# One layer of a hybrid decoder: numbering four tiles' expert slots a step earlier, and scattering one tile's rows only after the last tile's have landed

## The chip, the cores and the metric

One core of one Trainium2 chip runs the whole layer as one program. The metric is the device time of one execution in microseconds; lower is better. A median over three runs is given, and one execution was taken with the hardware profiler. The engines are TensorE (PE; its weight loads are PEld), VectorE (DVE), ScalarE (ACT), GpSimd (POOL) and SyncE (SP), each of which works through a list of its own, and DMA queues that SP and POOL issue to.

## The reference, cut to what matters

The layer has three parts: a token mixer, a cross-attention into 256 memory tokens, and a grouped mixture of experts. Cross-attention output is added to the scaled stream and normalized; the normalized rows are routed to 2 of 16 experts.

```python
xa = memory_cross_attention(x, mem, xa_wq[l], xa_wk[l], xa_wv[l], xa_wo[l])
x = layer_norm(DEEPNORM_ALPHA * x + xa, ln_xa_g[l], ln_xa_b[l])
ffn = grouped_moe(x, router_w, router_bias, expert_w_gate[l], expert_w_up[l], expert_w_down[l])
...
def grouped_moe(x, router_w, router_bias, w_gate, w_up, w_down):
    scores = jax.nn.sigmoid((t @ router_w).astype(jnp.float32))
    biased = (scores + router_bias.astype(jnp.float32)).reshape(-1, N_GROUPS, EXPERTS_PER_GROUP)
    group_score = jnp.sum(lax.top_k(biased, TOP_K)[0], axis=-1)
    sel_group = jnp.argmax(group_score, axis=-1)
    ...
    for e in range(N_EXPERTS):
        h = jax.nn.silu(t @ w_gate[e]) * (t @ w_up[e])
        y = y + combine[:, e:e + 1] * (h @ w_down[e])
```

There are 1024 positions of width 1024, in eight tiles of 128 rows, numbered 0 to 7.

## The kernel before, in words

The program is a row of blocks, each with one hand-written list of work per engine; inside a block engines wait for one another by semaphores alone, and at the end of a block they meet before the next one starts. The change lies in the block `cross_attend`; behind it comes `experts`.

In `cross_attend` each tile goes through a loop step. TensorE turns the tile, makes queries, scores, values and output sums (`outputs(t)`, into the banks `x_acc`); VectorE adds the residual and takes the statistics (`residual(t)`, L1604 to L1609); GpSimd makes the reciprocal root of the variance from them (L1788 and L1789, called `rstd(t)` here), and VectorE normalizes (`norm(t)`, L1615 and L1616, two steps behind). TensorE turns the normalized tile (`turn_x2`, L1403) and makes its router logits (`logits`, L1414), and ScalarE their exponentials (`negated`, L1539, tile `neg_exp`).

The routing is done in three batches of tiles, 0 to 3, 4 and 5, 6 and 7. Per batch VectorE ranks the experts (`rank_experts`, from L1634) and picks two per row (`choose`), TensorE counts by small matmuls how many rows above want the same expert (`place`, L1426 and L1429), and VectorE turns the counts into slot numbers (`number`, L1665 to L1678). An expert has 176 slots. GpSimd then writes each tile's rows of 1044 floats into a slot table in DRAM, by two indirect DMAs a tile, one for each of the two experts (`scatter`, L1770; semaphore `rows_scattered`, 16 a DMA). For expert 0 alone, TensorE gathers the rows itself (`first_rows`, L1456), and ScalarE copies them into `xgT` (L1586), so that the expert block can start without the table.

In `experts`, SyncE waits for all 16 scatters and fetches the rows of experts 1 and 0 (L1892); TensorE starts with gate and up matmuls of expert 0 (L2016) from `xgT`.

Of the kernel before, what the change touches and what calls it, by code (L numbers as in the profile page):

```python
# [17 lines left out]
NT = S // P  # L18
# [77 lines left out]
def over(ap, shape):  # L96
    return ap.broadcast_to(shape)
# [1134 lines left out]
def cross_attend(nc, k):  # L1232
# [73 lines left out]
    with nc.psum_tensor("x_tps", [P, 2, 512], f32) as tps, nc.psum_tensor("x_qps", [P, 512], f32) as qps, \  # L1306
# [26 lines left out]
        def _(pe):  # L1333
# [43 lines left out]
            def turn_probs(t):  # L1377
                pe.wait_ge(scaled, t + 1)
                pe.wait_ge(x_lo, t + 2 if t + 1 < NT else NT)
                for j in range(2 * XH):  # L1380
                    last = pe.transpose(tps[:, j // 4, (j % 4) * P:(j % 4 + 1) * P],
                                        prob[:, j // 2, (j % 2) * P:(j % 2 + 1) * P], ident)
                last.then_inc(p_t, 1)
# [33 lines left out]
            def place(n):  # L1417
                lo, hi = BATCHES[n]
                pe.wait_ge(chosen, n + 1)
                if n == 0:  # L1420
                    pe.wait_ge(consts_made, 3)
                    pe.wait_ge(exps, XH * NT)
                else:
                    pe.wait_ge(taken, NT)
                o = place_ps[n]
                last = pe.matmul(o, tri[:], sel_b[:, lo:hi, :].rearrange("p t e -> p (t e)"), start=True, stop=(hi == 1))  # L1426
                for t in range(hi - 1):
                    first = max(t + 1, lo)
                    last = pe.matmul(o[:, NE * (first - lo):NE * (hi - lo)], ones[:],  # L1429
                                     over(sel_b[:, t:t + 1, :], [P, hi - first, NE]), start=False, stop=(t == hi - 2))  # L1430
                last.then_inc(placed, 1)

            def outputs(t, heads=range(XH)):
                pe.wait_ge(o_lo, t + 1)
                if t == 0:
                    pe.wait_ge(w_lo, XH)
                    pe.wait_ge(v_taken, 2)
                if t:
                    pe.wait_ge(taken, t)
                for s in heads:  # L1440
                    for j in range(2):
                        o, c = acc[:, j, :], slice(512 * j, 512 * j + 512)
                        pe.matmul(o, ohi[:, s, :], k.xwo_hi[:, s, c], start=(s == 0), stop=False)
                        pe.matmul(o, ohi[:, s, :], k.xwo_lo[:, s, c], start=False, stop=False)
                        last = pe.matmul(o, olo[:, s, :], k.xwo_hi[:, s, c], start=False, stop=(s == XH - 1))
                if heads[-1] == XH - 1:
                    last.then_inc(summed, 1)
# [22 lines left out]
            for t in range(NT):  # L1470
                queries(t, range(4))
                if t:
                    turn_probs(t - 1)
                queries(t, range(4, KD))
                if t:
                    values(t - 1)
                if t == 0:
                    memory_values(1, range(0, 1))
                turn_queries(t)
                if t == 0:  # L1480
                    memory_values(1, range(1, 2))
                elif t < 3:
                    turn(t + 1)
                else:
                    turn_x2(t - 3)
                scores(t)
                if t >= 3:
                    logits(t - 3)
                if t == 0 or 3 <= t < NT - 1:
                    turn(t + 1)  # L1490
                if t == 0:
                    memory_values(1, range(2, KD))
                if t:
                    outputs(t - 1, range(XH if t < NT - 1 else XH - 1))
            turn_probs(NT - 1)
            outputs(NT - 2, range(XH - 1, XH))
            turn_x2(NT - 3)
            values(NT - 1)
            place(0)
            logits(NT - 3)  # L1500
            outputs(NT - 1)
            turn_x2(NT - 2)
# [86 lines left out]
        def _(dve):  # L1589
# [112 lines left out]
            for t in range(NT + 1):  # L1702
                if t == NT - 1:
                    rank_experts(0)
                if t:
                    dve.wait_ge(o_hi, t)
                    dve.tensor_tensor(olo[:].rearrange(flat), ops[:], ohi[:].rearrange(flat).bitcast(f32), ALU.subtract)\
                       .then_inc(o_lo, 1)
                if t == NT - 1:
                    choose(0)  # L1710
                if t < NT:
                    dve.wait_ge(scored, t + 1)
                    for j in range(2):
                        last = dve.tensor_reduce(nmx[:, 2 * j:2 * j + 2], sps[:, j, :].rearrange("p (h m) -> p h m", m=MEM), AX.X, ALU.max, negate=True)
                    last.then_inc(maxed, 1)
                if t + 1 < NT:
                    x_rest(t + 1)
                if t < NT:
                    dve.wait_ge(exps, XH * (t + 1))
                    link(dve.reciprocal(rinv[:], rsum[:]))  # L1720
                    dve.tensor_tensor(prob[:], prob[:], over(rinv[:, :, None], [P, XH, MEM]), ALU.mult).then_inc(scaled, 1)
                if t >= 2:
                    norm(t - 2)
                if t == 0:
                    take_values(1)
                    dve.memset(beats[:], 0.0)
                    link(dve.memset(gbeats[:], 0.0))
                    for s in range(XH):
                        dve.wait_ge(w_hi, s + 1)
                        dve.tensor_tensor(k.xwo_lo[:, s, :], rawo[:, s, :], k.xwo_hi[:, s, :].bitcast(f32), ALU.subtract).then_inc(w_lo, 1)  # L1730
                if t == NT:
                    number(0)
                    rank_experts(1)
                if t:
                    residual(t - 1)
# [16 lines left out]
        @block.gpsimd  # L1752
        def _(pool):
            chain = [0]

            def link(ins):
                chain[0] += 1
                ins.then_inc(pool_chain, 1)
                pool.wait_ge(pool_chain, chain[0])

            def scatter(n, tiles):
                pool.wait_ge(slots_made, n + 1)
                pool.wait_ge(weights_made, n + 1)
                if tiles[0] == 0:
                    pool.wait_ge(consts_made, 5)
                    pool.wait_ge(k.rows_zeroed, 16 * 2 * (SLOTS // P))
                for t in tiles:
                    pool.wait_ge(x2_made, t + 1)
                    for j in range(2):
                        pool.indirect_dma_start(k.xs_dram, bass.IndirectOffsetOnAxis(ap=k.slot[:, t, j:j + 1], axis=0), x1[:, t, :], None,  # L1770
                                                bounds_check=SLOTS - 1, oob_is_err=False).then_inc(k.rows_scattered, 16)

            imprecise = dict(allow_small_or_imprecise_dtypes=True)
            pool.memset(ones[:], 1.0).then_inc(consts_made, 1)
            pool.tensor_copy(tri[:], cst[:, C_TRI:C_TRI + P]).then_inc(consts_made, 1)
            pool.iota(base[:], [[CAP, NG], [NG * CAP, EG]], base=0, channel_multiplier=0, **imprecise).then_inc(consts_made, 1)
            pool.iota(x1[:, :, R_LOW + 1], [[P, NT]], base=-NOWHERE, channel_multiplier=1, **imprecise).then_inc(consts_made, 1)
            pool.memset(x1[:, :, R_LOW + 2:ROW], 0.0).then_inc(consts_made, 1)
            pool.iota(first_ids[:], [[1, CAP]], base=1, channel_multiplier=0, **imprecise).then_inc(consts_made, 1)
            link(pool.memset(half[:], -0.5))  # L1780
            pool.wait_ge(mix_var, 1)
            link(pool.tensor_scalar(mix_mv[:, 1:2], mix_mv[:, 1:2], EPS, None, ALU.add))
            pool.tensor_tensor(mix_rs[:], mix_mv[:, 1:2], half[:], ALU.pow).then_inc(mix_rstd, 1)
            for t in range(NT):
                if t == NT - 1:
                    scatter(0, [0])
                pool.wait_ge(var_ready, t + 1)
                link(pool.tensor_scalar(mv[:, t % 2, 1:2], mv[:, t % 2, 1:2], EPS, None, ALU.add))  # L1788
                pool.tensor_tensor(rs[:, t % 2:t % 2 + 1], mv[:, t % 2, 1:2], half[:], ALU.pow).then_inc(rstd_ready, 1)  # L1789
            scatter(0, [1, 2, 3])  # L1790
            scatter(1, [4, 5])
            scatter(2, [6, 7])

# [709 lines left out]
```

## Time and profile before

| | us |
|---|---|
| median of 3 runs | 958.38 |
| lowest and highest run | 955.35, 960.75 |
| the profiled execution by itself | 959.69 |
| span in its profile | 957.8 |
| TensorE busy | 925.9 |
| VectorE busy | 612.2 |
| ScalarE busy | 351.3 |
| GpSimd busy | 204.8 |

All times in the rows are counted from the start of the span. Engines work side by side, so the busy times do not add up; TensorE is busy 97% of the span by its records. The stretch that matters is about 640 to 700 us, the last tiles of `cross_attend` and the start of `experts`.

### The profile page before, as it was taken

The numbers are of one execution on the slowest core, as the hardware profiler recorded it, in microseconds if no ns is written. First come the engines' busy times: TensorE is split into PE (matmuls) and PEld (weight loads), VectorE is DVE, ScalarE is ACT, GpSimd is POOL, SyncE is SP. The second block draws the span as 40 slices with busy tenths as digits, with TensorE's granted clock in tenths as the row PEclk, the third lists the DMA queues.
The fourth block names the chain that finished last, engine by engine and source line by source line (L and its number), as shares of the span: only waits on it lengthen the run. The fifth ranks groups of instructions, "written<-read, shape, count | busy, mean of one in ns | idle before, by whom it ended". The sixth has DMA issues, their size and how long they took to land. (4 is left out here: it accounts for less than half of the span.)

```text
span 957.8 us, 15521 instructions
## 1 busy us (share of the span) xinstructions
PE 925.9 (97%) x5595; PEld 793.6 (83%) x5595; DVE 612.2 (64%) x1326; ACT 351.3 (37%) x737; POOL 204.8 (21%) x267
## 2 busy tenths in 40 slices
PE   7999999999999999999999999999699999999995
PEld 6899888787768888888867888889698989898984
DVE  6744341488677776645675454487445588888876
ACT  6133031354575555400024333431133244444442
POOL 0013100121161120012220000004200144444444
PEclk9999999999999999999999999999799999999998
DMA  9122001000699600710105000044678888989972
GB/s 309 69 89 88 1 18 50 1 1 1 216 414 411 243 23 13 255 64 1 67 32 207 6 1 1 1 176 166 229 265 300 292 311 306 332 326 337 338 273 100
DMA packets 54993, 151.64 MB, mean 158 GB/s; under 512 B 8720, under 2 KB 16144, under 8 KB 54928
## 3 DMA queue, kind: packets, MB, share of 16 engines
q1 hardware_dynamic: 47632, 133.82, 39.0%
q0 software_dynamic: 7296, 16.95, 4.7%
q8 instruction: 41, 0.67, 0.3%
q14 instruction: 24, 0.20, 0.1%
HBM read 107.62 MB, written 52.03 MB: 167 GB/s over the span
## 5 line engine op out<-in xcount | busy, mean ns | idle before, releaser
L2016 PE MATMUL h_ps<-xgT,e_gate_up 128*128 128x176 f32 x1024 | 157.1, 315 | 2.6 <-DVEq L2167 2.6
L2016 PEld LDWEIGHTS h_ps<-xgT,e_gate_up 128*128 128x128 f32 x1024 | 155.6, 192 | 4.4 <-issue 2.9
L270 PE MATMUL unit_ps<-whi,xhi 128*128 128x512 f32 (+1 forms) x256 | 98.1, 383 | 6.1 <-DVE wlo L308 6.1
L272 PE MATMUL unit_ps<-whi,xlo 128*128 128x512 f32 (+1 forms) x256 | 97.8, 382 | 0.0
L271 PE MATMUL unit_ps<-wlo,xhi 128*128 128x512 f32 (+1 forms) x256 | 97.7, 382 | 0.0
L270 PEld LDWEIGHTS unit_ps<-whi,xhi 128*128 128x128 f32 x256 | 48.6, 190 | 13.7 <-DVE xlo L352 6.1
L271 PEld LDWEIGHTS unit_ps<-wlo,xhi 128*128 128x128 f32 x256 | 48.6, 190 | 7.7
L272 PEld LDWEIGHTS unit_ps<-whi,xlo 128*128 128x128 f32 x256 | 48.5, 189 | 7.7
L2205 DVE SCALAR_TENSOR_TENSOR z<-y_ps,slot_weight,x_rows 128x512 f32<-128x512 f32 (+1 forms) x48 | 34.9, 750 | 23.9 <-PE y_ps L2029 23.5
L2119 ACT ACTIVATE ln_junk<-z,z_neg_mean 128x1024 f32<-128x1024 f32 (+1 forms) x24 | 27.6, 1149 | 45.5 <-issue 22.5
L1046 PE MATMUL t_ps<-constants,prob 128*128 128x128 f32 x288 | 41.2, 279 | 0.6 <-DVE prob_T L1194 0.4
L1063 PEld LDWEIGHTS o_ps<-prob_T,mla_v 128*64 128x64 f32 x576 | 30.8, 136 | 12.9 <-DVE prob_T L1194 8.9
L1063 PE MATMUL o_ps<-prob_T,mla_v 128*64 128x128 f32 x576 | 38.5, 278 | 3.0 <-DVE prob_T L1194 2.4
L2130 DVE TENSOR_TENSOR e_dn_lo<-e_down_raw,e_dn_hi 128x512 fp32r<-128x512 f32 x64 | 39.8, 678 | 0.8 <-ACT e_dn_hi L2092 0.8
L1194 DVE COPY prob_T<-t_ps 128x512 f32<-128x512 f32 (+3 forms) x48 | 29.7, 619 | 14.0 <-PE t_ps L1046 13.9
L1116 ACT ACTIVATE prob_T<-t_ps 128x128 f32<-128x128 f32 (+3 forms) x48 | 20.9, 436 | 47.1 <-PE t_ps L1046 47.1
L2092 ACT ACTIVATE e_dn_hi<-e_down_raw 128x512 fp32r<-128x512 f32 x64 | 35.1, 627 | 6.5 <-DVE ln_tmp L2175 4.6
L1046 PEld LDWEIGHTS t_ps<-constants,prob 128*128 128x128 f32 x288 | 31.4, 141 | 6.9 <-issue 5.4
L2146 DVE SCALAR_TENSOR_TENSOR ln_out<-ln_tmp,z_rstd,ln_b 128x1024 f32<-128x1024 f32 (+1 forms) x24 | 30.7, 1278 | 9.7 <-POOL z_rstd L1964 9.7
L862 ACT ACTIVATE mixT_hi<-s_ps 128x1024 fp32r<-128x1024 f32 x8 | 8.2, 1028 | 69.7 <-DVE s_ps L882 68.4
L1185 DVE TENSOR_REDUCE neg_max<-s_ps 128x1 f32<-128x640 f32 (+3 forms) x32 | 32.8, 1025 | 1.2
L1788 POOL TENSOR_SCALAR ln_mv<-ln_mv 128x1 f32<-128x1 f32 x8 | 1.8, 230 | 146.8 <-DVE ln_mv L1609 146.8
(379 smaller groups left out, 2223.9 us busy)
## 6 DMA issues: line engine op xcount, KB each, us to landing
e_gate_up<-w_gu SPq DMA_DIRECT2D x16, 2048.0 KB
e_down_raw<-w_dn SPq DMA_DIRECT2D x16, 1024.0 KB, 5.2
slot_rows<-zeros SPq DMA_DIRECT2D x22, 522.0 KB, 6.2
slot_sums<-zeros SPq DMA_DIRECT2D x22, 512.0 KB, 6.3
x_rows<-slot_rows SPq DMA_DIRECT2D x16, 522.0 KB, 6.0
slot_sums<-z SPq DMA_DIRECT2D x16, 512.0 KB, 6.4
wraw<-w_in SPq DMA_DIRECT2D x24, 256.0 KB, 4.5
xraw<-xT SPq DMA_DIRECT2D x16, 256.0 KB, 5.0
```

What stands on the lines that cost most here:

```text
L270: pe.matmul(o, hi, whi[:, s, 0:w], start=(s == 0), stop=False)
L271: pe.matmul(o, hi, wlo[:, s, 0:w], start=False, stop=False)
L272: last = pe.matmul(o, lo, whi[:, s, 0:w], start=False, stop=(s == KD - 1))
L1046: last = pe.transpose(tps[:, j, m * P:(m + 1) * P], prob[:, u % 2, j, m * P:(m + 1) * P], ident)
L1063: last = pe.matmul(ops[r, i % 2, (h // 2) * P:(h // 2 + 1) * P], k.v[:, m, h * MV:(h + 1) * MV], src, start=(m == 0), stop=(m == i))
L1185: dve.tensor_reduce(nmx[:, u % 2, 0:1], s[:, 0:(i + 1) * P], AX.X, ALU.max, negate=True).then_inc(max_ready, 1)
L1194: dve.tensor_copy(probT[:, v % 2, 0, 0:(z - a) * P], tps[:, 0, 0:(z - a) * P]).then_inc(pT_copied, 1)
L2016: end = pe.matmul(hps[:, m, gu * CAP:(gu + 1) * CAP], gate_up[:, b, s, w], xT[:, s, :], start=(s == 0), stop=(s == KD - 1))
L2092: act.activation(dn_hi[:, b, s, :], dn_raw[:, s, :], ACT.Copy).then_inc(dn_hi_done, 1)
L2130: dve.tensor_tensor(dn_lo[:, b, s, :], dn_raw[:, s, :], dn_hi[:, b, s, :].bitcast(f32), ALU.subtract).then_inc(dn_lo_done, 1)
L2146: dve.scalar_tensor_tensor(o[c][:], tmp[c][:], rs[r, c:c + 1], b_[r, :], ALU.mult, ALU.add).then_inc(out_made, 1)
L2205: dve.scalar_tensor_tensor(z[c][:, 512 * j:512 * j + 512], sums, wgt[r, b, c:c + 1], rest, ALU.mult, ALU.add, accum_out=out)\
```

## The change

Three things move, and one wait is added. TensorE's `place(0)` is issued ahead of the turn of the last tile's probabilities instead of behind its values. VectorE's `number(0)` is done in loop step 7, behind `norm(5)`, instead of in step 8 ahead of the second ranking. GpSimd issues the scatters of tiles 0 to 3 together ahead of the last `rstd`; before it issued tile 0's there and those of tiles 1 to 3 behind it. And GpSimd issues a tile's two scatters only when all the scatters of the tiles in front of it have landed.

```diff
@@ TensorE
+            place(0)
             turn_probs(NT - 1)
             outputs(NT - 2, range(XH - 1, XH))
             turn_x2(NT - 3)
             values(NT - 1)
-            place(0)
             logits(NT - 3)
@@ VectorE
-                if t >= 2:
+                if t == NT - 1:
+                    norm(t - 2)
+                    number(0)
+                elif t >= 2:
                     norm(t - 2)
...
                 if t == NT:
-                    number(0)
                     rank_experts(1)
@@ GpSimd, scatter(n, tiles)
                 for t in tiles:
                     pool.wait_ge(x2_made, t + 1)
+                    if t:
+                        pool.wait_ge(k.rows_scattered, 16 * 2 * t)
@@ GpSimd
             for t in range(NT):
                 if t == NT - 1:
-                    scatter(0, [0])
+                    scatter(0, range(4))
                 pool.wait_ge(var_ready, t + 1)
...
-            scatter(0, [1, 2, 3])
             scatter(1, [4, 5])
             scatter(2, [6, 7])
```

GpSimd's list at the end of `cross_attend`, before: the two instructions of `rstd(6)` end with the first row, and L1770 is the scatter.

```order
L1789 TENSOR_TENSOR ln_rs<-ln_mv,ln_half 128x1
L1770 DMA slot_rows<-x_72,slots 2816x1044 x2
L1788 TENSOR_SCALAR ln_mv<-ln_mv 128x1
L1789 TENSOR_TENSOR ln_rs<-ln_mv,ln_half 128x1
L1770 DMA slot_rows<-x_72,slots 2816x1044 x14
L1308 UNCONDITIONAL_BRANCH
```

The same place in the changed kernel, where the scatter is L1774 and `rstd` L1792 and L1793; L1308 is the end of the block in both.

```order
L1793 TENSOR_TENSOR ln_rs<-ln_mv,ln_half 128x1
L1774 DMA slot_rows<-x_72,slots 2816x1044 x8
L1792 TENSOR_SCALAR ln_mv<-ln_mv 128x1
L1793 TENSOR_TENSOR ln_rs<-ln_mv,ln_half 128x1
L1774 DMA slot_rows<-x_72,slots 2816x1044 x8
L1308 UNCONDITIONAL_BRANCH
```

Six scatters have moved ahead of `rstd(7)`.

VectorE's list in the same place, of the change against before (`norm(5)` is in the first two rows, L1604 to L1609 is `residual(6)`, L1707 is the olo step of the last tile, L1665 and L1666 begin `number(0)`).

```order
 L1615 SCALAR_TENSOR_TENSOR ln_tmp<-x_72,ln_mv,ln_g 128x1024
 L1616 SCALAR_TENSOR_TENSOR x_72<-ln_tmp,ln_rs,ln_b 128x1024
-L1604 SCALAR_TENSOR_TENSOR x_72<-x_72,x_acc 128x1024
-L1607 BN_STATS ln_st<-x_72 128x6 x2
-L1609 BN_AGGR ln_mv<-ln_st 128x2
-L1707 TENSOR_TENSOR xoT_lo<-x_ops,xoT_hi 128x512
-L1615 SCALAR_TENSOR_TENSOR ln_tmp<-x_72,ln_mv,ln_g 128x1024
-L1616 SCALAR_TENSOR_TENSOR x_72<-ln_tmp,ln_rs,ln_b 128x1024
 L1665 SCALAR_TENSOR_TENSOR fits<-x_sps,selected 128x64
 L1666 TENSOR_TENSOR slot_val<-x_sps,expert_base 128x64
```

`residual(6)`, the olo step and `norm(6)` now stand behind `number(0)` instead of ahead of it.

## Rows read from the trace of the kernel before

**Rows 1.** The page's first line.

```profile
span 957.8 us, 15521 instructions
```

**Rows 2.** Timeline of VectorE, 640 to 690 us: start, duration, instruction, idle time before it.

```profile
644.51 1.22 DVE L1604 SCALAR_TENSOR_TENSOR x<-x,x_acc 128x1024 f32<-128x1024 f32 x1 [0.33 <-PE x_acc L1445]
...
651.02 0.22 DVE L1665 SCALAR_TENSOR_TENSOR fits<-x_sps,selected 128x64 f32<-128x64 f32 x1
...
653.62 0.17 DVE L1678 TENSOR_SCALAR x<-slots 128x4 f32<-128x4 int32 x1
...
661.42 1.28 DVE L1615 SCALAR_TENSOR_TENSOR ln_tmp<-x,ln_mv,ln_g 128x1024 f32<-128x1024 f32 x1
...
664.05 0.19 DVE L1665 SCALAR_TENSOR_TENSOR fits<-x_acc,selected 128x32 f32<-128x32 f32 x1
...
680.96 0.16 DVE L1678 TENSOR_SCALAR x<-slots 128x2 f32<-128x2 int32 x1
```

**Rows 3.** Timeline of TensorE, 655 to 690 us.

```profile
664.62 1.04 PE L1403 MATMUL x_tps<-constants,x 128*128 128x128 f32 x8
...
667.89 1.85 PE L1414 MATMUL x_qps<-router_w,x2T 128*128 128x16 f32 x16
...
678.19 0.21 PE L1426 MATMUL x_acc<-selected_b,up_to 128*128 128x32 bf16 x1 [4.77 <-DVE selected_b L1652]
...
689.68 0.63 PE L2016 MATMUL h_ps<-xgT,e_gate_up 128*128 128x176 f32 x1 [2.63 <-DVEq L2167]
```

**Rows 4.** Timeline of ScalarE, 640 to 700 us.

```profile
673.95 0.18 ACT L1539 ACTIVATE neg_exp<-x_qps 128x16 f32<-128x16 f32 x1 [7.23 <-remote]
...
687.09 0.46 ACT L1586 ACTIVATE xgT<-x_acc 128x352 f32<-128x352 f32 x1
```

**Rows 5.** Windows: length, engines' busy times (PE first), granted clock, DMA share, GB/s.

```profile
680.50:682.75 2.25, 2.25 (x10) 2.25 (x9) 1.58 (x8) 0.00 (x0) 0.83 (x1) 0.50 0.00 0
682.75:684.00 1.25, 1.25 (x10) 1.25 (x9) 0.00 (x0) 0.00 (x0) 0.95 (x2) 0.99 0.28 110
691.00:693.00 2.00, 2.00 (x8) 2.00 (x8) 1.07 (x3) 0.86 (x2) 0.00 (x0) 0.50 0.80 213
```

**Rows 6.** Timeline of GpSimd, 640 to 700 us.

```profile
647.38 0.22 POOL L1788 TENSOR_SCALAR ln_mv<-ln_mv 128x1 f32<-128x1 f32 x1 [17.33 <-DVE ln_mv L1609]
647.69 0.57 POOL L1789 TENSOR_TENSOR ln_rs<-ln_mv,ln_half 128x1 f32<-128x1 f32 x1
654.76 1.24 POOL L1770 DMA_INDIRECT slot_rows<-x,slots  x1 [6.50 <-DVE x L1678]
656.30 0.97 POOL L1770 DMA_INDIRECT slot_rows<-x,slots  x1 [0.30 <-issue]
659.34 0.28 POOL L1788 TENSOR_SCALAR ln_mv<-ln_mv 128x1 f32<-128x1 f32 x1 [2.06 <-DVE ln_mv L1609]
...
660.52 1.10 POOL L1770 DMA_INDIRECT slot_rows<-x,slots  x1 [0.24 <-issue]
...
681.92 1.17 POOL L1770 DMA_INDIRECT slot_rows<-x,slots  x1 [8.20 <-DVE x L1678]
...
685.93 0.96 POOL L1770 DMA_INDIRECT slot_rows<-x,slots  x1 [0.30 <-issue]
```

**Rows 7.** SyncE's waits, 686 to 696 us: total, times, longest.

```profile
SPq L1308 <- PEq L1308: 55.3, 1, 55.3
```

**Rows 8.** Windows around the first tile's scatters, columns as in group 5.

```profile
654.76:656.50 1.74, 1.74 (x15) 1.58 (x12) 1.57 (x10) 1.02 (x1) 1.44 (x2) 1.00 0.00 0
656.50:659.25 2.75, 2.75 (x23) 2.72 (x23) 2.68 (x6) 0.18 (x1) 0.78 (x1) 1.00 0.92 378
659.25:659.50 0.25, 0.25 (x4) 0.25 (x3) 0.25 (x5) 0.00 (x0) 0.16 (x1) 1.00 0.31 117
```

**Rows 9.** A window at the end of the last scatter.

```profile
689.25:689.50 0.25, 0.00 (x0) 0.00 (x0) 0.00 (x0) 0.00 (x0) 0.22 (x2) 1.00 0.58 234
```

**Rows 10.** Timeline of SyncE, 643 to 700 us.

```profile
690.19 1.75 SPq L1892 DMA_DIRECT2D x_rows<-slot_rows  x4
```

## Prediction

> **What bounds the kernel now.** The span is 957.8 us [rows 1]; the stretch to read is the end of the cross-attention block, about 640 to 700 us, where four of the five engines stop and start again. I read the timelines of VectorE, GpSimd, TensorE and ScalarE there, then the windows for the DMA share and the granted clock, then SyncE's waits.
>
> The chain that ends last in this stretch runs over the last tile: `norm(7)` on VectorE starts at 661.42 and is over at 664.05 [rows 2]; TensorE turns that tile at 664.62 and ends its router logits at 669.74 (667.89 + 1.85) [rows 3]; ScalarE's `neg_exp` of them starts only at 673.95, 4.2 us after the last matmul that it needs, released by something that the profile calls remote [rows 4]; VectorE then ranks and chooses, TensorE has meanwhile run dry, sits idle 4.77 us and places the last two tiles at 678.19 [rows 3]. After that idle time the granted clock is 0.50, and it is 0.99 again only from 682.75 [rows 5]. VectorE ends the last slots at 681.12 [rows 2], GpSimd issues the last scatter at 685.93 and has issued it at 686.89 [rows 6], ScalarE's last copy of `xgT` ends at 687.55 [rows 4], and TensorE's first expert matmul starts at 689.68 [rows 3].
>
> Between the blocks the engines meet: SyncE waits 55.3 us at the block's end and is freed there together with TensorE's sequencer [rows 7]. So the expert block cannot start before the last engine has come to the end of its list. Before, ScalarE (687.55) was last and GpSimd (686.89) 0.7 us ahead of it: GpSimd's list has almost no slack.
>
> **The change, part by part.** Nothing is added or dropped but seven waits of GpSimd; instructions and DMAs are the same.
>
> *`number(0)` earlier on VectorE.* It takes 2.77 us (651.02 to 653.79) [rows 2]. Ahead of it now is `norm(5)`, which ends at 644.18 (`residual(6)` started at 644.51 after 0.33 idle) [rows 2], so it ends at 646.9 and `residual(6)` starts 2.4 us later. The olo step and with it TensorE's `outputs(7)` come about 1.5 us later; after it the old place of `number(0)` is empty and VectorE has caught up. What hides the 1.5 us is a longer idle time of TensorE further on (below); were that gone, the change would cost 1.5 us here.
>
> *`place(0)` earlier on TensorE.* Four short matmuls pass `turn_probs(7)`; the masks that they need were chosen long before. Some 0.1 to 0.3 us, paid back where they stood. Nothing in the sum.
>
> *Eight scatters ahead of the last `rstd`, each tile waiting for the landing of the one before.* This is the term that decides. On GpSimd the reciprocal root of tile 7 now stands behind the scatters of tiles 0 to 3; `norm(7)` waits for it, and behind `norm(7)` are `number(1)`, the turn of tile 7, its logits and the last placing. Let p be the time from one tile's first issue to the next one's.
>
> First issue: `rstd(6)` started 2.87 us after `residual(6)` (644.51 to 647.38), took 0.88, and a scatter behind a `rstd` begins 0.24 later [rows 2, 6]: 646.9 + 2.87 + 0.88 + 0.24 = 650.9 us, instead of 654.76.
>
> p: the scatter of tile 0 stood alone in the trace. Its first issue starts at 654.76, the second at 656.30 [rows 6]; the transfers run from 656.50 and end in the quarter from 659.25, about 659.33 [rows 8]. So 4.6 us is the least. The most: the very last tile's data ends near 689.40 and SyncE, which waits for that same semaphore, starts its fetch at 690.19, 0.8 later [rows 9, 10]: 4.6 + 0.8 = 5.4. I take 5.2, near the upper end, as SyncE's row sees the semaphore itself. From a release to GpSimd's next issue it was 0.80 and 0.98 us (681.12 to 681.92, 653.79 to 654.76) [rows 2, 6]; I take 0.8. So **p = 6.0**, bounds 5.4 and 6.4.
>
> By the Trainium skill, "DMA: Bandwidth & Descriptors", section on the anatomy of one DMA on the SWDGE path, one DMA costs a fixed 2.0 us, mostly the wait for the receipt of the last write, plus its bytes over 436 GB/s; for 128 rows of 1044 floats I estimate 3.2 us by that page, which with the second issue 1.54 us behind the first and the 0.8 makes p about 5.6, and the time would come out at 968.4 by the steps below. The windows of this trace put the landing a little later, and the sum goes by them.
>
> The steps behind it, with p = 6.0:
> - Tile 3's second issue is over at 650.9 + 3p + 2.2 (two issues of 0.96 and 0.30 between them [rows 6]) = 671.1; `rstd(7)` is then ready 1.0 later, at 672.1 (0.1 to start and the 0.88 again). Its input is there at 659.3, as before [rows 6], so all of this is waiting.
> - `norm(7)` starts at 672.2 instead of 661.42 and is over 2.63 later: 674.9.
> - From there to the last slots it was 17.1 us (664.05 to 681.12 [rows 2]). Taken off: 0.6 in which TensorE was still busy at 664.05, and the 4.2 of the remote wait, since that fell into the time of the dense scatters (670 to 674) and these are spread now. Added: 2.3, because TensorE idles near 9 us ahead of the turn and runs the first 4.6 us at 0.50 (as it did from 678.19 to 682.75, where the window ahead shows 0.50 [rows 3, 5]), which stands for 2.3 us of work. The place matmuls then find TensorE busy and the clock full. 17.1 - 0.6 - 4.2 + 2.3 = 14.6: slots of the last tiles at 689.5.
> - Tile 6 is issued 0.8 later, at 690.3. Tile 5 does not hold it longer: the second slots are ready by 677.6 at the latest (674.9 and the 2.77 of the larger `number(0)`), tile 4 goes at 678.4, tile 5 at 684.4 and lands at 689.6. Tile 7 follows p later, at 696.3, and is issued at 698.5. In short, GpSimd's list ends at 674.5 + 4p.
> - TensorE places the last tiles at 686.5 (2.94 ahead of the slots, as 678.18 was of 681.12) and is through 6.6 later (8.9 from 678.19 to 687.09, less 2.3 at full clock), near 693.1; ScalarE near 693.6 [rows 2 to 4]. GpSimd is last by 4.9 us. TensorE's first expert matmul came 2.13 after the last engine [rows 3, 4]: 700.6 instead of 689.68, **+10.9**.
> - TensorE then has idled 7 us instead of 2.63; half clock for 4.6 us instead of the 3.3 from 689.68 to 693, up to which it was still 0.50 [rows 3, 5]: **+0.6**.
> - The rows of the experts are fetched when tile 7 has landed, 696.3 + 5.2 = 701.5, 11.3 later than at 690.19 [rows 10]; before, they were not what TensorE waited for, and 0.4 more is inside that. Behind it the expert steps are the same.
>
> Sum: **+11.5 us**. The profiled execution took 959.69 us by itself, 1.3 above the median of the runs shown (958.38). 959.69 + 11.5 = 971.2 on the profiled one, 969.9 on the median; I say **970**. With the bounds of p: 5.4 gives GpSimd's end at 696.1 and +9.1, 6.4 gives about 700.4 (tile 6 then waits for tile 5's landing) and +13.4: 967.5 to 971.8.
>
> **The rivals.**
> - *The remote wait has nothing to do with the scatters.* Then it comes again behind the later logits: +4.2 on the same path, 974. For it: the profile does not name its cause. Against: the matmuls were over, ScalarE had nothing else to do, and the wait lies in the densest stretch of scatters. 0.10.
> - *GpSimd's late end holds nobody.* If the engines did not meet, TensorE would start behind ScalarE's copies at 693.6 + 2.1 = 695.7, +6.0, and with the clock 965. Against: SyncE's wait at the block's end [rows 7]. 0.07.
> - *A landing costs little beyond the transfers.* 2.8 us of data [rows 8] and 0.8 make p = 3.6; GpSimd's list would end at 688.9, 1.3 behind ScalarE's old end, with the clock +1.9: 960, no change that can be told. Against: issue and transfer of a tile lie one behind the other, 1.74 us pass before the first byte [rows 6, 8]. 0.08.
> - *The other side: the spread scatters win.* With p of 2 us or less `rstd(7)` is ready by 660.3, as before; the remote wait (4.2) and the half clock behind it (2.3) are gone, `outputs(7)` gives 1.5 back, which is 5.0 earlier on TensorE, and GpSimd's last pair leaves 4.4 of it: 954. It decides at p = 3.3, where GpSimd's list ends at 687.6 as ScalarE's did. In the trace of before nothing lands that fast; only a path that I have not seen could hide it. 0.05.
>
> **How the numbers follow.** The forecast (GpSimd held by landings, remote wait gone) has 0.70 and its own range of 967 to 973. The range that holds 8 in 10 reaches to the remote wait's rival above and to the third engine's below: 964.5 to 975.5. A measurement of this kernel tells about 0.5%, 4.8 us, from no change (its runs lie between 955.35 and 960.75). Faster by more: 0.05; within: 0.08; slower by more: 0.87.
>
> **What the next profile would show.** Right: eight scatters in pairs about 6 us apart from 651 on, GpSimd's last `rstd` of the block near 671, VectorE idle some 10 us ahead of `norm(7)`, TensorE idle near 9 us ahead of the turn of tile 7 with the clock at 0.50 behind it, no long wait before the last `neg_exp`, the first expert matmul near 700.6. Wrong: pairs under 4 us apart, or expert matmuls that start while GpSimd still scatters.

## Result, and the profile after

The changed kernel took 970.57 us, median of 3 runs (967.67 to 971.56), against 958.38: the ratio is 1.0112, with an interval of 1.0091 to 1.0133. It is slower by 12.2 us, and outside of the 0.5% that a measurement of this kernel can tell. The profiled execution took 970.57 us by itself, 10.9 more than the one of before; the span grew by 11.0. Among the runs behind all that follows, one execution of the kernel with the waits alone (1351.97 us) and one of the kernel with the early numbering alone (3311.95 us) fell into a slow state, and both are left out of the medians.

The page's first line of the kernel after, against [rows 1]:

```profile
span 968.8 us, 15527 instructions
```

The timeline of GpSimd in the kernel after (start, duration, engine, line, operation, idle time before it and what ended it), against [rows 6]. L1774 is the scatter, two issues a tile; L1793 is the second half of `rstd(7)`; L1931 belongs to the next block.

```profile
651.62 1.92 POOL L1774 DMA_INDIRECT slot_rows<-x,slots  x1 [0.51 <-issue]
...
660.05 0.97 POOL L1774 DMA_INDIRECT slot_rows<-x,slots  x1 [5.23 <-DMA slot_rows<-x,slots]
...
666.06 0.97 POOL L1774 DMA_INDIRECT slot_rows<-x,slots  x1 [3.78 <-issue]
...
671.74 0.96 POOL L1774 DMA_INDIRECT slot_rows<-x,slots  x1 [3.43 <-DMA slot_rows<-x,slots]
...
674.35 0.58 POOL L1793 TENSOR_TENSOR ln_rs<-ln_mv,ln_half 128x1 f32<-128x1 f32 x1
680.55 1.09 POOL L1774 DMA_INDIRECT slot_rows<-x,slots  x1 [5.62 <-DVE x L1678]
...
686.69 0.96 POOL L1774 DMA_INDIRECT slot_rows<-x,slots  x1 [3.78 <-DMA slot_rows<-x,slots]
...
692.62 0.96 POOL L1774 DMA_INDIRECT slot_rows<-x,slots  x1 [3.70 <-DMA slot_rows<-x,slots]
...
698.45 0.96 POOL L1774 DMA_INDIRECT slot_rows<-x,slots  x1 [3.61 <-DMA slot_rows<-x,slots]
699.72 0.96 POOL L1774 DMA_INDIRECT slot_rows<-x,slots  x1 [0.30 <-issue]
700.69 0.33 POOL L1931 IOTA slot_number<- 128x32 f32 x1
```

First issues of a tile stand 8.43, 6.01 and 5.68 us apart ahead of `rstd(7)`, and 6.14, 5.93 and 5.83 behind it. Before, the ten issues of tiles 1 to 5 followed one another with 0.3 us between them, and so did the last four. `rstd(7)` is ready at 674.93 (674.35 + 0.58); before, it was ready 0.24 ahead of the issue at 660.52, at 660.28 [rows 6].

VectorE after, against [rows 2]: the last of `number(0)`, the first half of `norm(7)`, and the last slots.

```profile
647.30 0.16 DVE L1678 TENSOR_SCALAR x<-slots 128x4 f32<-128x4 int32 x1
...
674.96 1.28 DVE L1615 SCALAR_TENSOR_TENSOR ln_tmp<-x,ln_mv,ln_g 128x1024 f32<-128x1024 f32 x1 [13.30 <-POOL ln_rs L1793]
...
691.25 0.16 DVE L1678 TENSOR_SCALAR x<-slots 128x2 f32<-128x2 int32 x1
```

TensorE after, against [rows 3]: the turn of tile 7, its router logits, the placing of the last two tiles, the first expert matmuls.

```profile
677.62 1.97 PE L1403 MATMUL x_tps<-constants,x 128*128 128x128 f32 x8 [10.88 <-DVE x L1616]
...
682.35 1.85 PE L1414 MATMUL x_qps<-router_w,x2T 128*128 128x16 f32 x16
...
688.48 0.19 PE L1426 MATMUL x_acc<-selected_b,up_to 128*128 128x32 bf16 x1 [0.60 <-DVE selected_b L1652]
...
700.50 11.72 PE L2019 MATMUL h_ps<-xgT,e_gate_up 128*128 128x176 f32 x64 [4.98 <-DVEq L2170]
```

ScalarE after, against [rows 4]: `neg_exp` of the last two tiles, and the last copy of `xgT`.

```profile
684.24 0.18 ACT L1539 ACTIVATE neg_exp<-x_qps 128x16 f32<-128x16 f32 x1 [3.59 <-PE x_qps L1414]
...
695.56 0.47 ACT L1586 ACTIVATE xgT<-x_acc 128x352 f32<-128x352 f32 x1
```

VectorE sits idle 13.30 us for `rstd(7)` alone, and TensorE 10.88 us for `norm(7)`. Behind that the tail is shorter than before: the logits end at 684.20 (682.35 + 1.85) and `neg_exp` starts 0.04 later, where 4.2 us passed before; the placing waits 0.60 us instead of 4.77 [rows 3]. TensorE's first expert matmul starts at 700.50, 10.8 us later than before. The row gives L2170 on VectorE's queue as what released it: that is an entry at the head of VectorE's list for the expert block, which VectorE comes to only when the engines have met. In the windows, TensorE's granted clock after its long idle time, against [rows 5] (columns: window, its length, busy time and instructions of each engine, granted clock as a share of 2.4 GHz, DMA share, GB/s):

```profile
674.00:677.62 3.62, 0.00 (x0) 0.00 (x1) 2.59 (x3) 0.00 (x0) 0.84 (x2) 0.50 0.52 213
677.62:682.00 4.38, 4.38 (x22) 4.38 (x23) 1.91 (x12) 1.02 (x1) 1.15 (x2) 0.67 0.00 0
682.00:683.50 1.50, 1.50 (x16) 1.50 (x14) 0.00 (x0) 0.00 (x0) 0.91 (x1) 1.00 0.87 356
```

It is granted 0.50, the level of 1.2 GHz, at the end of the idle time, a mean of 0.67 over the first 4.38 us of work, and the whole 2.4 GHz by 682.

### The profile page after: what moved, and what is told of

It reads as the page before. It is cut to its first block and busy times, and to the rows that moved or that the text cites. A ratio compares the mean times of both kernels' runs of the same rounds, so it can differ in the third digit from the quotient of the medians.

```text
span 968.8 us, 15527 instructions
## 1 busy us (share of the span) xinstructions
PE 926.7 (96%) x5595; PEld 793.5 (82%) x5595; DVE 611.8 (63%) x1326; ACT 351.1 (36%) x737; POOL 204.6 (21%) x267
## 5 line engine op out<-in xcount | busy, mean ns | idle before, releaser
L1194 DVE COPY prob_T<-t_ps 128x512 f32<-128x512 f32 (+3 forms) x48 | 29.7, 619 | 14.0 <-PE t_ps L1046 13.9
L1792 POOL TENSOR_SCALAR ln_mv<-ln_mv 128x1 f32<-128x1 f32 x8 | 1.8, 229 | 147.1 <-DVE ln_mv L1609 147.1
```

Source lines behind the costliest of these rows:

```text
L1194: dve.tensor_copy(probT[:, v % 2, 0, 0:(z - a) * P], tps[:, 0, 0:(z - a) * P]).then_inc(pT_copied, 1)
```

## Experiments

Each time is a median, beside the kernel before on the same chip; the ratio, with an interval of 95%, is that of the runs and not of the two medians. `rstd(7)` means the time at which it is ready, "first expert matmul" that of TensorE.

| kernel | us | before, us | ratio (interval) | `rstd(7)` | first expert matmul |
|---|---|---|---|---|---|
| no landing waits (after without them) | 954.91 | 959.18 | 0.9960 (0.9946 to 0.9974) | 663.18 | 685.25 |
| landing waits alone (on before) | 968.38 | 959.18 | 1.0107 (1.0084 to 1.0131) | 660.16 | 698.05 |
| early numbering alone (on before) | 961.18 | 959.18 | 1.0020 (1.0007 to 1.0033) | 661.46 | 691.74 |
| waits ahead of tiles 1 to 3 (after) | 966.84 | 958.89 | 1.0084 (1.0066 to 1.0102) | 674.59 | 697.58 |
| waits ahead of tiles 4 to 7 (after) | 959.96 | 958.89 | 1.0006 (0.9996 to 1.0016) | 663.12 | 688.18 |
| waits ahead of tiles 2, 4, 6 (after) | 960.13 | 959.68 | 1.0008 (0.9997 to 1.0019) | 669.23 | 690.84 |
| waits ahead of tiles 1 to 3 (before) | 958.73 | 959.68 | 0.9996 (0.9987 to 1.0005) | 660.68 | 687.96 |
| short rows (on before) | 958.77 | 959.68 | 0.9993 (0.9984 to 1.0003) | 659.98 | 688.71 |
| three tiles early, no waits | 953.92 | 959.68 | 0.9941 (0.9927 to 0.9954) | 660.71 | 683.28 |

The kernel before was also taken again with the profiler by itself:

> The kernel before, profiled once more. If the 4.2 us between the last logits of tile 7 and ScalarE's neg_exp belong to the dense scatters, the wait is there again at about the same size (3 to 5 us), since nothing of the scatters has changed; if it was one execution's accident, neg_exp follows the logits within 0.1 us and TensorE reaches the experts near 683 to 685 instead of 689.7.

It took 959.7 us. The late `neg_exp` of [rows 4] is there again: the logits end at 670.41 (668.56 + 1.85 on TensorE) and `neg_exp` starts at 674.51, so the gap belongs to the kernel and not to one execution.

### Are the waits the whole cost?

The changed kernel without its seven waits, everything else kept:

```diff
                     pool.wait_ge(x2_made, t + 1)
-                    if t:
-                        pool.wait_ge(k.rows_scattered, 16 * 2 * t)
```

> The changed kernel without the waits for landings; the early numbering and all eight scatters ahead of the last rstd stay. Theory (the landing waits are the cost): eight issues end near 662.4, the last rstd is ready near 663.4 instead of 674.9, norm(7) ends near 666, and the kernel loses all of the 12 us: 954 to 961, the lower end if the remote wait does not come back, the upper if it does. Rival (a rstd behind eight scatters is enough, or the early numbering costs): 966 to 971.

954.91 us, 4.3 below before. So the three moves gain together, and the waits cost about 16.5 us (12.2 + 4.3). Eight scatters in a row need 10.8 us (651.40 to 662.23) and put `norm(7)` off by 1.8 us (663.22, against 661.42). The late `neg_exp` is in this trace too, but at the other logits; ScalarE, both rows:

```profile
663.69 0.18 ACT L1539 ACTIVATE neg_exp<-x_qps 128x16 f32<-128x16 f32 x1 [5.46 <-remote]
...
671.53 0.18 ACT L1539 ACTIVATE neg_exp<-x_qps 128x16 f32<-128x16 f32 x1 [3.06 <-PE x_qps L1414]
```

The logits of tile 6 end at 660.24, and their `neg_exp`, with the remote release, starts 3.4 us later, where it holds nothing up; those of tile 7 end at 671.49 and are taken up at once.

The waits alone, on the kernel before:

```diff
                     pool.wait_ge(x2_made, t + 1)
+                    if t:
+                        pool.wait_ge(k.rows_scattered, 16 * 2 * t)
```

> The kernel before with the landing waits alone: the last rstd stands behind one tile's scatters as before and is not late. Theory (GpSimd must be at the end of its list before any engine starts the experts): tiles 1 to 7 go 5.9 us apart from about 660.8, tile 7 at 696, the engines meet near 696.5, first expert matmul near 698.3, 966 to 969, although norm(7) is on time and the last neg_exp comes without the remote wait, near 670. Rival (only the late rstd costs, GpSimd's late end holds nobody): 952 to 955.

968.38 us, 9.2 above before. Here `rstd(7)` stands ahead of tile 1's scatter and is on time (660.16), the last `neg_exp` is on time too (logits to 669.63, `neg_exp` at 669.67), and ScalarE's last copy of `xgT` ends at 681.57. That profit is worth nothing, as GpSimd begins its last issue only 15.7 us later: its last two issues, and TensorE's first expert matmuls, of this kernel:

```profile
696.01 0.97 POOL L1772 DMA_INDIRECT slot_rows<-x,slots  x1 [3.54 <-DMA slot_rows<-x,slots]
697.28 0.97 POOL L1772 DMA_INDIRECT slot_rows<-x,slots  x1 [0.30 <-issue]
```

```profile
698.05 12.22 PE L2018 MATMUL h_ps<-xgT,e_gate_up 128*128 128x176 f32 x64 [16.98 <-DVEq L2169]
```

TensorE sat idle 16.98 us, to 0.77 us behind the start of GpSimd's last issue, for an engine whose results expert 0 does not need. That GpSimd's late end holds nobody, which would have put this kernel at 952 to 955, is refuted.

The numbering alone, with tile 0's scatter ahead of `rstd(7)` and tiles 1 to 3 behind it, as before:

```diff
+            place(0)
             turn_probs(NT - 1)
...
-            place(0)
...
+                if t == NT - 1:
+                    norm(t - 2)
+                    number(0)
...
-                    number(0)
```

> Only place(0) and number(0) earlier, tile 0's scatters ahead of the last rstd and tiles 1 to 3 behind it as before, no landing waits. Theory (the early numbering costs TensorE some 1.5 to 2 us that the wait of the last tile no longer hides): 958 to 961. Rival (the early numbering is what costs): 966 to 971.

961.18 us, 2.0 above before and 0.2 above the expected range. The turn of tile 7 comes at 667.60 instead of 664.62, and the last `neg_exp` is late again (676.62 for logits that end at 672.72). The prediction had named 1.5 us for this, hidden under TensorE's idle time ahead of the turn; here that idle time is missing, and it costs 2.0.

### Which of the waits cost?

The changed kernel with the waits ahead of tiles 1 to 3 only, which stand ahead of `rstd(7)`, and with those ahead of tiles 4 to 7 only, which stand behind it:

```diff
-                    if t:
+                    if 1 <= t <= 3:
                         pool.wait_ge(k.rows_scattered, 16 * 2 * t)
```

> The changed kernel with landing waits ahead of tiles 1 to 3 only, those that stand ahead of the last rstd. If the late rstd (674.9) is the greater part, nothing behind it comes sooner than the last slots at 691.4 allow: four issues from 692, engines meet near 696, first expert matmul near 698, 965 to 969. If it is the waits behind the rstd that count, the first expert matmul comes near 691 and the kernel is 958 to 962.

```diff
-                    if t:
+                    if t >= 4:
                         pool.wait_ge(k.rows_scattered, 16 * 2 * t)
```

> The changed kernel with landing waits ahead of tiles 4 to 7 only. The last rstd is ready near 663, as without waits; tile 4 goes near 669 and then one tile each 5.9, tile 7 near 686.6, the engines meet near 687 and the first expert matmul comes near 688.7. If the late rstd is the greater part of the loss: 956 to 960. If the waits behind it are: 965 or more.

966.84 and 959.96 us, which is 8.0 and 1.1 above before, and 12.2 and 5.3 above the kernel without waits. Both lie where they were expected, and together (17.5) they are 1 us more than the seven waits cost. With the first three waits alone, TensorE's rows are nearly those of the kernel after:

```profile
677.29 1.97 PE L1403 MATMUL x_tps<-constants,x 128*128 128x128 f32 x8 [10.75 <-DVE x L1616]
...
688.13 0.19 PE L1426 MATMUL x_acc<-selected_b,up_to 128*128 128x32 bf16 x1 [0.60 <-DVE selected_b L1652]
...
697.58 11.29 PE L2019 MATMUL h_ps<-xgT,e_gate_up 128*128 128x176 f32 x64 [2.41 <-issue]
```

TensorE is held 10.75 us ahead of the turn of tile 7, as `norm(7)` is late, and its chain carries that to the end; GpSimd is not last any more, and the wait ahead of the expert matmuls is down to 2.41. With the last four waits alone, `rstd(7)` and the turn are early, and GpSimd is last again; its last issue, and TensorE's first expert matmuls:

```profile
687.41 0.97 POOL L1774 DMA_INDIRECT slot_rows<-x,slots  x1 [0.30 <-issue]
```

```profile
688.18 12.34 PE L2019 MATMUL h_ps<-xgT,e_gate_up 128*128 128x176 f32 x64 [5.12 <-DVEq L2170]
```

Half the waits, in the kernel after:

```diff
-                    if t:
+                    if t and t % 2 == 0:
                         pool.wait_ge(k.rows_scattered, 16 * 2 * t)
```

> The changed kernel with a landing wait only ahead of every second tile (2, 4 and 6), so that two tiles are in flight. Theory (what costs is how late GpSimd comes to the last rstd and to the end of its list): three landings instead of seven, the last rstd ready near 666 instead of 674.9, first expert matmul near 688 to 689, 956 to 960. Rival (any wait for a landing in that list costs as much as seven): 966 or more.

960.13 us, just above what was expected. Tile 2 waits until 663.51, `rstd(7)` is ready at 669.23, and the first expert matmul starts at 690.84 where 688 to 689 was expected. The waits ahead of tiles 4 and 6 had been met when GpSimd came to them (both were released by VectorE's slots). So one wait ahead of `rstd(7)` costs all that the rest of the change gains.

### Can the late `neg_exp` be had without the cost?

Before shows `neg_exp` late by 4.2 us, in a row of ten issues. The kernel before with waits only where they stand behind `rstd(7)` and ahead of those logits:

```diff
                     pool.wait_ge(x2_made, t + 1)
+                    if 1 <= t <= 3:
+                        pool.wait_ge(k.rows_scattered, 16 * 2 * t)
```

> The kernel before with landing waits for tiles 1 to 3 alone. Theory: they end near 675, while GpSimd has nothing else to do before the last tiles' slots at 677, so its list ends near 685 and holds nobody; the scatters are sparse when the last logits end near 669.7, the remote wait is gone and the first expert matmul comes near 685: 953 to 956. Rival (the waits cost wherever they stand): 962 to 966.

958.73 us: neither the gain of 953 to 956 nor the loss of 962 to 966. The mechanism worked (logits to 670.14, `neg_exp` at 670.18), but tile 3 was issued only at 675.01, and ten issues in a row behind it lasted to 687.40. This row held back other signals of TensorE instead. Its last two gatherings end at 680.87 and 681.48; ScalarE, which copies them into `xgT` within 0.1 us of their end in the kernel before, took them 2.8 and 3.7 us late:

```profile
683.69 0.46 ACT L1586 ACTIVATE xgT<-x_ops 128x352 f32<-128x352 f32 x1 [1.70 <-remote]
685.14 0.46 ACT L1586 ACTIVATE xgT<-x_acc 128x352 f32<-128x352 f32 x1 [0.99 <-remote]
```

TensorE's row and SyncE's fetch of the experts' rows:

```profile
687.96 12.57 PE L2018 MATMUL h_ps<-xgT,e_gate_up 128*128 128x176 f32 x64 [6.48 <-issue]
```

```profile
692.31 1.75 SPq L1894 DMA_DIRECT2D x_rows<-slot_rows  x4
```

The first expert matmul is 1.7 us earlier than before, but the 64 matmuls take 12.57 us behind 6.48 us of idle time (11.42 before, from 689.68 to 701.10), and the rows are fetched 2.1 us later than at 690.19 [rows 10]. Expert 1's first matmul is 0.6 us earlier than before (706.70, against 707.26): most of the gain was given back in the next block.

Whether the gap comes from the bytes in flight or from the issuing: the kernel before, with the rows of tiles 1 to 5 cut to 64 floats and sent to another table, so that the experts' sums lack these tiles:

```diff
+                        table, row = (k.short_dram, x1[:, t, 0:64]) if 1 <= t <= 5 else (k.xs_dram, x1[:, t, :])
-                        pool.indirect_dma_start(k.xs_dram, bass.IndirectOffsetOnAxis(ap=k.slot[:, t, j:j + 1], axis=0), x1[:, t, :], None,
+                        pool.indirect_dma_start(table, bass.IndirectOffsetOnAxis(ap=k.slot[:, t, j:j + 1], axis=0), row, None,
```

> The kernel before with tiles 1 to 5 scattered as rows of 64 floats into another table: as many issues at the same places, a sixteenth of the bytes; those tiles' rows are left out of the experts. If the 4.2 us before the last neg_exp come from the transfers, neg_exp follows the logits within 0.1 us and the kernel is 953 to 956; if they come from GpSimd's issuing, the wait of about 4 us stays and it is 957 to 960.

958.77 us. The last of the ten issues in a row, and the last `neg_exp`:

```profile
672.53 0.97 POOL L1771 DMA_INDIRECT short_rows<-x,slots  x1 [0.30 <-issue]
```

```profile
673.58 0.18 ACT L1539 ACTIVATE neg_exp<-x_qps 128x16 f32<-128x16 f32 x1 [7.12 <-remote]
```

The logits end at 669.47, `neg_exp` starts 4.1 us later, with a sixteenth of the bytes. So it goes with the number of issues, or of the rows that they write, and not with the bytes.

### A version that beats both

No waits; `number(0)` behind the olo step of tile 7, so that `residual(6)` and that step are not put off; tiles 0 to 2 ahead of `rstd(7)`, tile 3 behind it:

```diff
+                if t == NT:
+                    number(0)
                 if t >= 2:
...
-                    scatter(0, [0])
+                    scatter(0, [0, 1, 2])
...
-            scatter(0, [1, 2, 3])
+            scatter(0, [3])
```

> No landing waits; number(0) behind the last tile's olo step instead of ahead of residual(6), tiles 0 to 2 scattered ahead of the last rstd and tile 3 behind it. Theory: TensorE's outputs(7) is on time again (1.5 us), the last rstd is ready near 661 instead of 663, and no scatters are dense when the last logits end: 952 to 954, a little faster than the kernel without landing waits (954.9). Rival (the early numbering gives all of the gain): 956 to 959.

953.92 us, median of five runs (952.20 to 954.12), 5.8 below before: the ratio is 0.9941 (0.9927 to 0.9954). The late `neg_exp` now falls on tile 6, where it is free; the last logits come when GpSimd has made two issues of a row of four. ScalarE's two rows and TensorE's first expert matmuls:

```profile
660.81 0.18 ACT L1539 ACTIVATE neg_exp<-x_qps 128x16 f32<-128x16 f32 x1 [4.59 <-remote]
...
669.52 0.18 ACT L1539 ACTIVATE neg_exp<-x_qps 128x16 f32<-128x16 f32 x1 [3.06 <-PE x_qps L1414]
```

```profile
683.28 9.78 PE L2017 MATMUL h_ps<-xgT,e_gate_up 128*128 128x176 f32 x64 [2.41 <-issue]
```

The expert matmuls start 6.4 us earlier than before, and the 64 of them take 9.78 us at a granted clock of 1.00 throughout; before it was 11.42, begun at 0.50 [rows 5]. That second gain is mostly lost again to the wait for the experts' rows (5.52 us on VectorE, against 2.81 before): expert 1's first matmul is 6.6 us earlier than before (700.63, against 707.26).

## Why the prediction came out near, and where it did not hold

The forecast of 970 is 0.6 us from the median, and its mechanism is the one that the runs show: landings hold GpSimd, `rstd(7)` stands behind them, and the engines meet late. But two of its terms missed by about 2 us each, in opposite directions, and cancelled: that the number came so near is luck.

**The numbering.** `number(0)` ends at 647.46 (646.9 was predicted) and the first scatter is issued at 651.62 (650.9).

**The time from tile to tile, mis-sized at the first.** p was taken as 6.0. Five of the six are 5.68 to 6.14; the first is 8.43, and 8.36 in the kernel with waits ahead of tiles 1 to 3. By the Trainium skill, "DMA: Bandwidth & Descriptors", anatomy of one DMA on the SWDGE path, p was estimated at 5.6; the five agree within 0.6, the first does not. The windows from the first issue to the second tile's, of the kernel after, answer to [rows 8]:

```profile
651.62:654.00 2.38, 2.38 (x12) 1.98 (x11) 2.27 (x4) 0.00 (x0) 2.08 (x2) 1.00 0.00 0
654.00:657.25 3.25, 3.25 (x20) 2.77 (x20) 2.74 (x13) 0.00 (x0) 0.82 (x1) 1.00 0.81 325
657.25:657.50 0.25, 0.25 (x4) 0.25 (x3) 0.25 (x1) 0.10 (x1) 0.00 (x0) 1.00 0.07 17
657.50:659.25 1.75, 1.75 (x15) 1.56 (x13) 1.68 (x4) 0.93 (x1) 0.00 (x0) 1.00 0.04 14
659.25:660.05 0.80, 0.80 (x9) 0.80 (x9) 0.73 (x8) 0.00 (x0) 0.00 (x1) 1.00 0.00 0
```

The first issue took 1.92 us, where tile 0's took 1.24 [rows 6]. Then the bulk is over near 657.25, but a share of 0.04, which is less than the 0.06 of one engine of sixteen, goes on until 659.25, in seven packets one behind another, and GpSimd goes on 0.80 after that. In [rows 8] the transfer of the same tile ended without such a tail. By the Trainium skill, same page, section on why a DMA increments its semaphore by 16, each of the sixteen engines adds its one when its own share has landed; a single late engine then holds the wait, and the rows agree with that. Why one engine trails there is open. The step that failed here is "4.6 + 0.8 = 5.4" as the most for a landing: it was 7.6 here (651.62 to 659.25), 0.7 of it in the issue and 2.0 in the tail.

**The tail behind `norm(7)`.** `norm(7)` is over at 677.56, 2.7 later than predicted, mostly for the first 8.43. From there to the last slots it was 13.85 us, against 14.6 predicted: the remote wait was gone and the placing of the last tiles found TensorE busy, as written. The term for the half clock was too large. It was taken as 2.3 us lost, over 4.6 us at 0.50; a mean of 0.67 over the first 4.38 us is a loss of 1.4, and the 0.9 between the two covers the difference.

**What holds tile 6.** The sum let the last slots (plus 0.8) release tile 6; in the trace tile 5's landing did, at 692.62, 1.2 us behind the slots. The prediction had the two 0.1 apart (689.5 and 689.6); tiles 4 and 5 came 2.2 later than it said and the slots 1.9, which decided it. Tile 7 then goes at 698.45, where 696.3 was predicted: 2.2 us too early.

**The end of the block: the step that failed.** The prediction said that GpSimd's list ends when its last issue does (698.5) and that TensorE comes 2.13 behind the last engine. The last issue starts at 699.72 and is over at 700.68, but TensorE's first expert matmul starts at 700.50, while GpSimd still scatters; that was named as a sign that would show the prediction wrong, and it does show this step wrong. The same stands in three kernels whose pairs each waited for a landing: 0.78 us from the start of the last issue to the first expert matmul after (699.72 to 700.50), 0.77 with the waits alone (697.28 to 698.05), 0.77 with the last four waits (687.41 to 688.18). The prediction's own two numbers make that 3.06 (700.6 less 697.54, the start of an issue that is over at 698.5). So 2.2 us too early for tile 7 and 2.3 too much for the meeting cancel. By the Trainium skill, "Perfetto Trace Analysis", the section on a DMA instruction of GpSimd, a sequencer can fetch its next instruction as soon as this one has been pushed into the wait queue, before it runs; the rows agree, with the end of the list reached before the issue that stands last in it is over. Both kernels also open this block with the option `no_gpsimd_drain=True`; no run was made without it. With the step the claim falls that GpSimd had 0.7 us of slack before: its last issue began at 685.93 [rows 6], which by 0.78 lets TensorE go at 686.7. TensorE went at 689.68, so I estimate the slack at 3.0.

That GpSimd was last in the kernel after does hold: TensorE's last gathering matmuls end at 695.52, and TensorE's wait behind these was 2.41 in four kernels in which GpSimd's last issue had begun 1.7 us ahead of the first expert matmul, and so did not hold it (no waits, waits ahead of tiles 1 to 3, of 2, 4 and 6, three tiles early). 695.52 + 2.41 = 697.93, so GpSimd cost the last 2.6 us, and the rival in which its late end holds nobody is out.

**The expert block.** SyncE's waits in the kernel after, against [rows 7], and its fetch of the experts' rows, against [rows 10]:

```profile
SPq L1308 <- PEq L1308: 65.9, 1, 65.9
SPq L1895 <- DMA slot_rows<-x,slots: 3.6, 1, 3.6
```

```profile
704.09 1.75 SPq L1895 DMA_DIRECT2D x_rows<-slot_rows  x4
```

The fetch comes 13.9 us later than before; 11.3 was predicted, and 2.2 of the difference is tile 7's issue, 0.4 its landing. From expert 0's first matmul to expert 1's it is 18.24 us, against 17.58 before: +0.66, where 0.6 was predicted for the clock. But the 64 matmuls took only 0.3 more (11.72, in TensorE's rows above, against 11.42), and 0.34 is TensorE's idle time when the rows are late; TensorE's and VectorE's rows:

```profile
714.05 0.47 PE L2030 MATMUL y_ps<-e_dn_hi,h_hi 128*128 128x512 f32 x1 [0.34 <-issue]
```

```profile
712.64 0.16 DVE L2136 TENSOR_TENSOR slot_is_high<-x_rows,slot_number 128x2 f32<-128x2 f32 x1 [6.45 <-DMA x_rows<-slot_rows]
```

VectorE waited 6.45 us for the rows. The prediction's "0.4 more is inside that" mis-sized what a late fetch costs; the term was right in sum and not in what it is made of. Behind the first step the expert steps are nearly the same (15.88 for the second one in both).

**The remote wait.** It was put down to dense scatters, and that holds for `neg_exp` in every trace: late by 2.6 to 4.2 us for logits that end behind five or more issues in a row (before twice, the numbering alone, the short rows; the logits of tile 6 without waits, with the last four waits, and with three tiles early), and never late where GpSimd had issued three or fewer in a row. In all seven it starts only when the row of issues is over, 0.1 to 1.7 us behind its end (before: 673.72 and 673.95). That is no rule for every signal: the two late copies in the kernel with waits ahead of tiles 1 to 3 on before start at 683.69 and 685.14, while that row of ten goes on to 687.40. By the short rows, "dense" does not mean bytes; issues and rows written were the same in number there, so these two are not told apart. What inside the chip holds the signal back is not settled: no record names it.

The sum on the profile: 10.8 at the first expert matmul, 11.5 at expert 1's, 11.0 on the span, as the later steps give some back, and 10.9 on the profiled execution. The medians differ by 12.2, and the interval of the ratio (0.9 to 1.3%, or 8.7 to 12.7 us) holds both.

## What to carry to other kernels

A wait on an engine's list is paid by everything that stands behind it there: three landing waits, which set tiles 5.7 to 8.4 us apart, ahead of two tiny instructions of 0.88 us cost 12.2 us here, while with the same scatters in the same place and no waits `norm(7)` was only 1.8 us later and the kernel gained 4.3. A wait at the end of a list costs what it puts off the meeting of the engines, if another engine is not last anyway (5.3 us for four waits here). Before spreading dense DMA issues, look for what else can be moved into their shadow: here the late signal could be put on a tile whose logits nobody needs yet.

## What the runs showed of the hardware

- ScalarE's `neg_exp` was released 2.6 to 4.2 us after TensorE's last matmul when GpSimd had issued five or more indirect DMAs in a row up to then, with rows of 4176 bytes and with rows of 256 alike; with three or fewer it was 0.04. Inside one row of ten issues, two copies of ScalarE were released 2.8 and 3.7 us late too, while the row still went on.
- A landing that GpSimd waited for took 5.7 to 6.4 us from one tile's first issue to the next one's in most cases, but 8.4 for the first tile of the row in two kernels, and 7.8 once (667.18 to 675.01): in the kernel after, packets of the first tile trailed the rest by 2 us.
- An indirect scatter took 0.96 to 0.97 us to issue in most places, up to 1.6 among the first two of a row, and 1.92 for tile 0's in the kernel after and the five others that issued it there, beside `norm(6)` on VectorE. Whether that is the cause was not tried.
- The engines met before GpSimd's last issue was over: TensorE's first matmul started 0.77 to 0.78 us after its start in three kernels. It was 1.52 in the one with ten issues in a row, but there ScalarE's last copy ended 2.36 us ahead of that matmul, where it was 2.13 before, so that ScalarE may have been last.
- Expert 0's 64 gate and up matmuls took 9.78 us in the fastest kernel, whose granted clock stayed at 1.00 behind an idle time of 2.41 us; without the waits, behind the same 2.41, they took 11.46 at a granted 0.75 over the first 6.8 us. What decides between the two is open.
